# A gated-recurrence decoder block on eight cores: a wait ahead of the second tile's loads, smaller matmul tiles in the tree's last two levels, and a state update moved in front of the first level

**Trace summary.** One profiled execution on the slowest core, in us unless ns is written; L12 is line 12 of the kernel. 1 busy time (PEld: TensorE's weight loads), 2 busy tenths in 40 slices (PEclk: granted clock), 3 DMA queues, 4 the chain that ended last, 5 costly groups with the idle time before them and its releaser, 6 DMA issues. The chain is left out here.

```text
span 299.7 us, 3824 instructions; the slowest of 8 cores (296.9 to 299.7 us)
## 1 busy us (share of the span) xinstructions
PE 293.0 (98%) x1512; PEld 250.1 (83%) x1512; DVE 203.2 (68%) x235; ACT 134.6 (45%) x162; POOL 1.3 (0%) x7
## 2 busy tenths in 40 slices
PE   8999999999999999999999999999999999999992
PEld 8888888888888889889888888887888889888881
DVE  0799759977997466387274568599775956533692
ACT  3997546222436336436374422345142440504582
POOL 0000000000000000001000000000000000000000
PEclk9989999999999999999999999999999999999998
DMA  6994545132026563364653522262742519680101
GB/s 161 295 324 143 186 126 146 71 139 73 0 84 185 153 203 113 106 213 141 209 176 119 197 71 70 81 169 103 212 126 85 163 49 267 232 273 27 46 0 70
DMA packets 13985, 42.00 MB, mean 140 GB/s; under 512 B 1552, under 2 KB 4368, under 8 KB 13968
## 3 DMA queue, kind: packets, MB, share of 16 engines
q1 hardware_dynamic: 13680, 41.24, 44.6%
q10 hardware_dynamic: 288, 0.52, 0.6%
HBM read 41.23 MB, written 0.52 MB: 139 GB/s over the span
## 5 line engine op out<-in xcount | busy, mean ns | idle before, releaser
L563 DVE TENSOR_TENSOR w_lo<-w_raw,w_hi 128x1024 fp32r<-128x1024 f32 x51 | 61.9, 1223 | 47.6 <-ACT w_hi L380 46.4
L380 ACT ACTIVATE w_hi<-w_raw 128x1024 fp32r<-128x1024 f32 x51 | 53.9, 1058 | 40.9 <-DMA w_raw<-w_units 10.5
L924 PE MATMUL BW<-v_hi,h_hi 128*128 128x512 f32 x128 | 51.8, 404 | 0.0
L924 PE MATMUL BW<-v_lo,h_hi 128*128 128x512 f32 x128 | 50.0, 391 | 0.0
L924 PE MATMUL BW<-v_hi,h_lo 128*128 128x512 f32 x128 | 49.9, 390 | 0.0
L435 ACT ACTIVATE v_pre<-BW,rin 128x512 f32<-128x512 f32 x14 | 9.7, 691 | 55.7 <-PE BW L924 55.7
L924 PEld LDWEIGHTS BW<-v_lo,h_hi 128*128 128x128 f32 x128 | 24.0, 188 | 5.3
L924 PEld LDWEIGHTS BW<-v_hi,h_lo 128*128 128x128 f32 x128 | 24.1, 189 | 4.4
L924 PEld LDWEIGHTS BW<-v_hi,h_hi 128*128 128x128 f32 x128 | 24.1, 188 | 4.3
L416 ACT ACTIVATE FS<-FS 128x1024 f32<-128x1024 f32 x8 | 8.5, 1062 | 19.6 <-DVE FS L614 19.5
L624 DVE TENSOR_TENSOR_SCAN FS<-FS,zero 128x896 f32<-128x896 f32 x8 | 16.2, 2021 | 0.3
(11 more groups left out here) (202 smaller groups left out, 548.7 us busy)
## 6 DMA issues: line engine op xcount, KB each, us to landing
w_raw<-w_units SPq DMA_DIRECT2D x59, 512.0 KB, 4.3
rinB<-gains SPq DMA_DIRECT2D x3, 512.0 KB, 5.7
kT<-w_units SPq DMA_DIRECT2D x3, 512.0 KB, 5.8
w_raw<-w_first SPq DMA_DIRECT2D x7, 192.0 KB, 10.3
kT<-x_t SPq DMA_DIRECT2D x2, 512.0 KB, 8.1
v_own<-x_t SPq DMA_DIRECT2D x1, 512.0 KB, 10.1
S<-x_t SPq DMA_DIRECT2D x1, 512.0 KB, 10.2
Q<-x_t SPq DMA_DIRECT2D x1, 512.0 KB, 11.2
```

Of the source, the lines that this page charges most:

```text
L380: act.activation(like_raw(split_target(unit, w_hi, v_hi), n), raw(n), ACT.Copy).then_inc(hi_ready, 1)
L563: dve.tensor_tensor(like_raw(split_target(unit, w_lo, v_lo), n), raw(n), like_raw(split_target(unit, w_hi, v_hi), n).bitcast(f32), ALU.sub ...
L924: mm = pe.matmul(BW[:, t % 2 * HALF:(t % 2 + 1) * HALF], x[:, k, tile], w[:, cols], start=(k == 0 and i == 0), stop=(k == KT - 1 and i == ...
```

**Timings so far.**

| what | value |
|---|---|
| time, median of 3 runs | 301.99 us (301.51 to 302.06) |
| profiled execution: time / span of its slowest core (core 7) | 301.57 us / 299.7 us |
| spans of cores 0 to 7 | 298.0, 298.2, 296.9, 298.5, 298.2, 297.7, 299.5, 299.7 us |
| mean granted TensorE clock, cores 0 to 7 | 0.995, 0.998, 0.997, 0.999, 0.995, 0.998, 0.988, 0.989 |
| core 7: TensorE busy / VectorE / ScalarE | 98% / 68% / 45% of the span |
| core 7: waits of TensorE that the profile names | 1.1 us for the first memset; 0.3 us of L1064 (a level) for VectorE's h_lo, L712 |
| core 7: first slab and first x tile, issue to landing | 5.7 and 6.1 us |
| core 7, 8 to 20 us: DMA | nearly all of the time busy, 250 to 370 GB/s |

**Task.**

```python
x  = rmsnorm(x, norm1_g); proj = x @ w_in
f  = lb + (1 - lb) * sigmoid(f_logit)
q, k, v, g = silu(q), 1 - f, i_in, log(f)          # per head, (T, 128)
G  = cumsum(g)                                     # within a chunk
A[t, s] = sum_d q[t, d] * k[s, d] * exp(G[t, d] - G[s, d])    for s <= t
o  = A @ v + (q * exp(G)) @ S                      # S: state before the chunk
S  = exp(G_last) * S + (k * exp(G_last - G)).T @ v
y  = rmsnorm_per_head(o) * rec_norm_g * silu(rec_gate)
out = rmsnorm(x_in + concat(y_pool, y) @ w_out) * final_norm_g
```

**Modification.** Three edits. SyncE waits for the first weights slab to land before it issues the loads of the second x tile and all that come behind it. The state update ("state", 1, 1) goes in front of ("level", 0) in the list. In levels 7 and 8 (m = 32 and 64) TensorE computes only the valid blocks: a stationary tile of m keys columns and a moving tile of m query columns each, two a head at m = 32 (16 matmuls instead of 8, of 32x32) and one a head at m = 64 (8 matmuls, of 64x64); at m = 64 VectorE copies the 64 partitions plainly instead of by a mask.

```diff
+TILED = 32
...
-    + own("rg", 0, 1) + [("level", 0), ("state", 1, 1), ("V", 1, 2, 0, 4), ("level", 1), ("pairs", 1), ("V", 1, 2, 4, 8), ("level", 2)]
+    + own("rg", 0, 1) + [("state", 1, 1), ("level", 0), ("V", 1, 2, 0, 4), ("level", 1), ("pairs", 1), ("V", 1, 2, 4, 8), ("level", 2)]
...
             sp.dma_start(X[0][:, HALF:T], x_t[0][:, HALF:T]).then_inc(x_loaded[0], 16)
+            sp.wait_ge(first_loaded[0], 16)
             for k in range(1, KT):
                 sp.dma_start(X[k], x_t[k]).then_inc(x_loaded[k], 16)
...
-                dve.copy_predicated(dst, mask.bitcast(u32).to_broadcast(list(dst.shape)),
-                                    T1.rearrange("p (h n m) -> p h n m", h=HEADS, m=m)).then_inc(at_ready, 1)
+                if 2 * m == P:
+                    dve.tensor_copy(dst[m:P], T1[m:P].rearrange("p (h n m) -> p h n m", h=HEADS, m=m)).then_inc(at_ready, 1)
+                else:
+                    dve.copy_predicated(dst, mask.bitcast(u32).to_broadcast(list(dst.shape)),
+                                        T1.rearrange("p (h n m) -> p h n m", h=HEADS, m=m)).then_inc(at_ready, 1)
...
                     for h in range(HEADS):
-                        q = pair_half(Q[:, h * P:(h + 1) * P], m, 0)
-                        mm = pe.matmul(T1[:, h * P // 2:(h + 1) * P // 2], K[:, h * P:(h + 1) * P], q, start=True, stop=True)
+                        if m >= TILED:
+                            for n in range(P // (2 * m)):
+                                c, keys = h * P + 2 * n * m, slice(2 * n * m + m, 2 * (n + 1) * m)
+                                mm = pe.matmul(T1[keys, h * P // 2 + n * m:h * P // 2 + (n + 1) * m], K[:, c + m:c + 2 * m], Q[:, c:c + m],
+                                               start=True, stop=True)
+                        else:
+                            q = pair_half(Q[:, h * P:(h + 1) * P], m, 0)
+                            mm = pe.matmul(T1[:, h * P // 2:(h + 1) * P // 2], K[:, h * P:(h + 1) * P], q, start=True, stop=True)
```

**Effect.** The kernel now needs 0.51% less time.

| what | before | with the change |
|---|---|---|
| time, median of 11 runs each | 301.85 us (301.51 to 302.24) | 300.30 us (299.44 to 301.46) |
| ratio, 95% interval | | 0.9949 [0.9937, 0.9961] |
| profiled execution: time / span of its slowest core | 301.57 us / 299.7 us (core 7) | 300.30 us / 298.4 us (core 6) |
| spans, mean of the 8 cores | 298.3 us | 296.6 us |
| mean granted clock, cores 6 and 7 | 0.988, 0.989 | 0.989, 0.992 |

The kernel is faster by 0.5%, 1.55 us, and its runs lie further apart here (2.0 us from fastest to slowest, 0.7 us before; in a later comparison of the same two kernels it was 0.6 and 0.8 us). This is the page of the kernel after: busy time by engine, and TensorE's row of the 40 slices.

What follows compares the result with a forecast made beforehand. TensorE, busy for 98% of core 7's span, was taken to bound the kernel. Savings of 0.85 + 0.5 + 0.3 + 0.1 = 1.75 us from 301.99 gave 300.2 us, range 298.9 to 301.6 at 8 in 10.

Steps and rivals of the forecast that it cites:

- level 7: TensorE's 32x32 products: 32 pairs at a quarter each would save 0.85 us; 0.5 us taken, since pace may not hold.
- the state update: Moved in front of level 0, it fills the 0.3 us that L1064 waits for h_lo: 0.3 us saved.
- level 8: TensorE's 64x64 products: 16 pairs at half of 106 ns if pace follows the columns loaded, 0.85 us saved.
- the start: Core 3's 1.67 us gap before the first product nearly goes; core 7 gains nothing there; no new wait: 0.1 us saved.
- The strongest way to the other side: A small tile costs a full one's 106 ns per pair: level 8 saves nothing, level 7 doubles, 303.3 us; slower: 0.11.

**Why the prediction was right in its total and where it missed.**

The prediction said 300.2 us in a range of 298.9 to 301.6, from a sum of 1.75 us; measured were 300.30 us and 1.55 us less. Two of its terms were too small (level 7 and the state update), one was too large (level 8) and one had the wrong sign (the start). These errors nearly cancel, so that the total came so close is luck; that the gain would come from TensorE's own list was right.

**What made the kernel faster.** TensorE is busy for 97 to 98% of the span, so its own list sets the time, and the change shortens that list by about 2.0 us: 1.49 us by the small tiles of levels 7 and 8 and 0.55 us by the state update in front of level 0 (both read from start to start over the same work). With the wait at the start left out, the kernel took 298.65 us beside 300.81 before, 0.9931 [0.9912, 0.9950], 2.1 us less, and with the small tiles alone 299.47 us, 0.9953 [0.9936, 0.9971], 1.4 us less. That is the main cause. The whole change keeps 1.55 us of it (0.9949 [0.9937, 0.9961]), since the wait gives about half a microsecond back (below).

**The levels: the pace right at 64 columns, the tiles side by side not foreseen.** The prediction took a pace that follows the columns loaded (half of 106 ns for the 64x64 products of level 8), which saves 0.85 us, and for the very short 32x32 products of level 7 it took 0.5 us. The sum of 1.35 us was near the measured 1.49, but neither term was.

Level 8 saved only 0.52 us. Its pace did halve, from one matmul start every 112 ns to one every 58 ns, and from the first to the last start it takes 0.92 us instead of 1.62. What the term left out are the edges: the second small matmul starts 107 ns behind the first, the step in front of the group is 0.98 us for 0.89 and the one behind its last matmul 0.15 us for 0.08.

Level 7 saved 0.97 us, nearly twice the term. Its products lie in two column tiles in turn (a column tile is the part of TensorE's columns, and so of the output partitions, that a small product takes; here partitions 32 to 63 and 96 to 127), and these run side by side: two matmuls start 7 ns apart, and the next two 32 ns behind them. With the same 32x32 products ordered so that the column tile stays, one started every 32 ns and level 7 took 1.03 us instead of 0.63. Level 8's 64 keys lie in one column tile (output partitions 64 to 127) and have no partner.

The Trainium skill, "TensorE: Matmul & The Clock Gate", section "LDWEIGHTS (loading the stationary operand)", puts a load at columns / 1.2 ns; by it 128, 64 and 32 columns would be 107, 53 and 27 ns. The traces are near it, at 112, 58 and 32 ns from start to start in one column tile, with one exception: 32 loaded columns with 64 moving ones took 56 ns. The Trainium skill's "TensorEngine Tiling (Array Packing)", section "Key Properties", says that different tiles can load weights and multiply in parallel; the starts 7 ns apart, and the 0.63 us against 1.03 us, agree with that.

**The state update: right, too small.** The prediction priced it by the 0.29 us of idle time that the profile shows for h_lo. It was worth 0.55 us over the stretch: the wait held one matmul up by 0.44 us, and the step behind it took 0.11 us more than usual. The two kernels that differ by this move alone (small tiles with and without it, both without the wait at the start) measured 0.66 us apart by their ratios; their intervals overlap, so the times alone can't tell 0.3 from 0.66.

**The start: this step failed.** The wait holds the loads of the second x tile, and all behind them, until the first weights slab has landed. The prediction said that the first product would come sooner on some cores, and on core 3 it did: the slab was there at 5.44 us instead of 6.62, and the gap of 1.67 us in front of the first product is gone. (The prediction put that gap down to the x tile; by the trace ScalarE had waited for the slab until 6.62, and for the tile only 0.21 us after that.) It also said that the second tile "should land near 9 us", that there was "no new wait", and put a gain of 0.1 us on it. In fact the wait ties the second tile's issue to the landing of the first slab, and holding the other loads back doesn't make that landing early everywhere: by ScalarE's first copy it was there at 4.4 to 6.1 us by core with the change and 4.6 to 6.7 before. Where it is 6.1 us, the second tile is issued at 6.08 instead of 1.65, lands at 11.1, ScalarE prepares the tile (1.15 us) and then the slab (0.51), and TensorE, due at 11.56, starts at 12.76. Four cores had the second tile by about 9 us, as predicted; on the other four it came at 9.8 to 11.1 us, and one of these sets the time. How long the held loads then take differs too: in a second profiled execution of the whole change, two cores issued them at 5.17 and 5.23 us, and one lost nothing at the second slab and the other 1.75 us. Put behind the second tile's loads instead, the same wait leaves no gap there on any core, and the kernel took 298.38 us where the whole change took 299.10 beside it. The wait alone, on the kernel before, gave 1.0010 [0.9996, 1.0023]: no gain, and a loss that its interval doesn't settle. The intervals of the moved wait and the whole change overlap by 0.0002 ([0.9911, 0.9937] and [0.9935, 0.9963]), but every one of the five runs with the moved wait was faster than all five of the whole change. So there is a loss, and its size, 0.5 to 0.7 us, is known roughly; that the gap comes from the late issue is shown by its going with it. That the moved wait is better than no wait at all is not shown: 0.9924 and 0.9931 lie well within each other's intervals.

**The strongest way to the other side** (a small tile costs the same 106 ns) did not come: the groups of small tiles took 67 and 20 ns a pair.

**What to carry to other kernels.**

Where one engine's static list is the limit, price an edit by the time from start to start over the same work, from a row in front to the second row behind: here the idle time that the profile names understated the state move by half, and a group's own rows overstated each level by 0.1 us. The small column tiles paid most where neighbouring products alternated between column tiles, and the order of two loops decided that. A wait that holds back a load to speed up another must be priced on the core where the first one lands last, by following the held one through to the engine that needs it.

**What the runs showed of the hardware.**

- Starts of float32 matmuls with 128 contracted rows, each with its own weight load, inside one column tile: every 112 ns with 128 loaded and 64 moving columns, 58 ns with 64 and 64, 32 ns with 32 and 32. Two column tiles in turn ran side by side: two matmuls started 7 ns apart, every 32 ns with 32 and 32 columns and every 56 ns with 32 and 64. As group times with entry and exit these are 106, 67 and 32 ns a pair, and 20 and 32 ns a pair.
- Going from the large tiles to the small ones makes the step in front longer: 0.31 us from the start of the last large product to the first small one, where a large one follows in 0.23 us.
- Behind a wait TensorE's first step from a 512-column product to the next took 0.33 to 0.34 us instead of 0.23, at every gap in front of the second slab's products.
- The first slab of 204 KB lands at 4.1 to 7.3 us, by core and run (read from ScalarE's first copy of it), in all eight profiled executions, though it is issued first and at 0.73 us. With everything behind the first tile held back the latest core had it at 6.1 to 6.3 us, and with the second tile's loads let through at 7.0. What splits the cores into early and late ones was not tried.
- In the first comparison cores 6 and 7 were granted a mean clock of 0.81, between TensorE's two levels of 1.2 and 2.4 GHz, for about 11 to 12 us: from 14.6 to 26.5 us before the change and from 17.8 to 28.5 us after it. In the profiled executions of the experiments their mean clock was 0.994 or more, and the kernel before took 1.0 to 1.3 us less. This view of core 6 after (busy time by engine, clock, DMA share, GB/s) shows the fall. Ahead of it TensorE had been busy from 7.37 us on but for the 1.04 us gap. Core 7 after has no gap and fell as late; core 6 before was busy from 7.53 us on and fell 3 us sooner. Why the fall came later with the change was not tried.

```profile
16.00:20.00 4.00, 4.00 (x17) 3.30 (x17) 3.88 (x4) 4.00 (x7) 0.00 (x0) 0.89 1.02 309
20.00:24.00 4.00, 4.00 (x17) 3.33 (x16) 4.00 (x6) 3.89 (x6) 0.00 (x0) 0.81 1.01 321
```
